# A hybrid encoder trunk on eight cores: key and attention stages in one block, S5 outputs between key units, and a reordered input stage

**Trace summary.** One profiled execution on the slowest core, in us unless ns is written; L12 is line 12 of the kernel. 1 busy time (PEld: TensorE's weight loads), 2 busy tenths in 40 slices (PEclk: granted clock), 3 DMA queues, 4 the chain that ended last, 5 costly groups with the idle time before them and its releaser, 6 DMA issues. The chain is left out here.

```text
span 486.4 us, 7627 instructions; the slowest of 8 cores (477.3 to 486.4 us)
## 1 busy us (share of the span) xinstructions
PE 405.7 (83%) x3003; PEld 367.7 (76%) x3003; DVE 341.9 (70%) x697; ACT 209.9 (43%) x378; POOL 68.3 (14%) x73
## 2 busy tenths in 40 slices
PE   0898792876979998799699878999988779899777
PEld 0898792776979998799699645566777679889467
DVE  7764778895059999555556744799935998976790
ACT  5743401325640300444432414777533456647720
POOL 1000003300220030137532110111000220000000
PEclk9999897759889999799889997899998778888868
DMA  7984258833036020013200004010008555942021
GB/s 210 327 299 140 88 177 103 199 102 122 1 37 116 35 86 1 1 44 88 88 1 0 1 26 148 0 46 1 2 1 249 211 173 174 291 142 87 1 86 44
DMA packets 16852, 48.06 MB, mean 99 GB/s; under 512 B 5504, under 2 KB 6016, under 8 KB 16672
## 3 DMA queue, kind: packets, MB, share of 16 engines
q1 hardware_dynamic: 15472, 43.24, 28.6%
q0 software_dynamic: 768, 2.16, 3.4%
q10 hardware_dynamic: 576, 2.16, 1.3%
HBM read 43.69 MB, written 2.69 MB: 95 GB/s over the span
## 5 line engine op out<-in xcount | busy, mean ns | idle before, releaser
L230 PE MATMUL wide<-x_hi,w_hi_a 128*128 128x352 f32 (+1 forms) x224 | 75.3, 336 | 30.4 <-DVE w_lo_a L216 30.4
L230 PE MATMUL wide<-x_lo,w_hi_a 128*128 128x352 f32 (+1 forms) x224 | 74.4, 332 | 0.0
L230 PE MATMUL wide<-x_hi,w_lo_a 128*128 128x352 f32 (+1 forms) x224 | 74.1, 331 | 0.0
L230 PEld LDWEIGHTS wide<-x_hi,w_hi_a 128*128 128x128 f32 x224 | 47.7, 213 | 31.3 <-DVE w_lo_a L216 17.8
L1139 DVE RECIPROCAL squares<-squares 128x352 f32<-128x352 f32 (+1 forms) x16 | 34.0, 2127 | 29.6 <-ACT squares L1027 29.6
L209 ACT ACTIVATE w_hi_a<-w_raw_a 128x1024 fp32r<-128x1024 f32 x32 | 33.2, 1048 | 42.1 <-DMA w_raw_a<-w_even 18.6
L230 PEld LDWEIGHTS wide<-x_hi,w_lo_a 128*128 128x128 f32 x224 | 47.8, 214 | 0.0
L230 PEld LDWEIGHTS wide<-x_lo,w_hi_a 128*128 128x128 f32 x224 | 47.8, 213 | 0.0
L216 POOL TENSOR_TENSOR w_lo_a<-w_raw_a,w_hi_a 128x1024 fp32r<-128x1024 f32 x13 | 31.2, 2409 | 70.5 <-ACT w_hi_a L209 70.5
L952 PE MATMUL wide<-w_hi_a,x_hi 128*128 128x256 f32 (+1 forms) x104 | 31.2, 300 | 7.7 <-DVE k_or_s L1035 4.6
L216 DVE TENSOR_TENSOR w_lo_a<-w_raw_a,w_hi_a 128x1024 fp32r<-128x1024 f32 x19 | 23.6, 1243 | 13.9 <-ACT w_hi_a L209 13.8
(11 more groups left out here) (366 smaller groups left out, 1097.8 us busy)
## 6 DMA issues: line engine op xcount, KB each, us to landing
w_raw_a<-w_even SPq DMA_DIRECT2D x24, 512.0 KB, 4.4
w_raw_b<-w_odd SPq DMA_DIRECT2D x12, 512.0 KB, 4.9
ca<-x_rows SPq DMA_DIRECT2D x8, 512.0 KB, 10.4
w_raw_a<-w_odd SPq DMA_DIRECT2D x6, 512.0 KB, 4.9
w_raw_b<-wo_odd SPq DMA_DIRECT2D x5, 512.0 KB, 4.0
x_ring<-x_cols SPq DMA_DIRECT2D x3, 704.0 KB, 9.5
k_or_s<-x_cols SPq DMA_DIRECT2D x3, 704.0 KB, 12.8
w_raw_a<-wo_even SPq DMA_DIRECT2D x4, 512.0 KB, 8.7
```

Of the source, the lines that this page charges most:

```text
L230: ins = nc.tensor.matmul(out, w[:, k], x[:, k, cols], start=(k == 0 and n == 0), stop=(k == KD - 1 and n == 2))
```

**Starting point.**

- median of 3 runs: 486.49 us (484.63 to 486.62)
- profiled execution: 488.13 us
- its span, slowest core (7): 486.4 us
- spans of the other cores: 477.3 to 482.7 us
- mean granted TensorE clock, core 7: 0.890
- PE busy: 405.7 us (83%)
- VectorE (DVE) busy: 341.9 us (70%)
- ScalarE (ACT) busy: 209.9 us (43%)
- GpSimd (POOL) busy: 68.3 us (14%)

**Task.**

```
z = _rmsnorm(h, norm_g) @ w_in
q, k, v, g_sb, u, g_ssm = jnp.split(z, ...)
q = _rmsnorm(q.reshape(..., SB_HEADS, HEAD_DIM), q_g)      # k the same
y_sb = _stick_breaking(q, k, v) * silu(g_sb)
    # z = q k / 8; tail = reversed cumulative sum of log_sigmoid(-z); w = exp(log_sigmoid(z) + tail)
y = gelu(_s5_scan(u, ...))
y = y * sigmoid(y @ w_glu + b_glu) * silu(g_ssm)
h = h + concatenate([y_sb, y]) @ w_out
```

**Modification.** It has four parts. (1) The key stage and the attention stage are written as five functions each, one per engine, and one block runs them one behind the other on each engine (`run_both`), so no barrier stands between. What the barrier kept apart is now kept apart by waits: `score(0)` and `score(1)` wait for the banks that the key stage used last (`left_by_keys`), and the scores of a pair for its `finished` keys. (2) The four `y` banks, their GELU, their transposes (now key `turn`), the clearing and the placing of the diagonal queries move into the key units; the buffers `yT`, `q_diagonal` and `q_meta` lie in `ca` and `u_query`, which the outputs have used up. (3) In the key units ScalarE takes the root of unit u-1 ahead of the squares of unit u. (4) In the input stage the loads, squares, keeps and S5 turns stand in another order.

```
+def run_both(nc, keys_part, attention_part):
+    with nc.Block() as block:
+        @block.sync
+        def _(sp):
+            keys_part[0](sp)
+            attention_part[0](sp)
...
 # input stage
-    order = [..., ("u", 2, 0), ("ms", 0), ("u", 2, 1), ("u", 0, 2), ("u", 1, 2),
-             ("ms", 1), ("u", 2, 2), ("u", 3, 0), ("ms", 2), ("u", 3, 1), ("u", 3, 2)]
+    order = [..., ("u", 2, 0), ("ms", 0), ("u", 2, 1), ("u", 0, 2), ("ms", 1),
+             ("u", 1, 2), ("u", 2, 2), ("ms", 2), ("u", 3, 0), ("u", 3, 1), ("u", 3, 2)]
             row(2)
+            row(3)
             piece(4)
             piece(5)
+            send_tiles(m, sp, 4)
+            row(4)
+            row(5)
             sp.dma_start(braw, a["b_states"]).then_inc(b_loaded, 16)
...
-            for t in range(3, NBLK):
+            send_tiles(m, sp, 5)
+            for t in range(6, NBLK):
                 row(t)
...
+            turn_inputs(0, 2)
             keep_u(0, 2)
             keep_u(1, 2)
             keep_u(2, 2)
             rest_tile(m, dve, TILE["gs1"])
-            turn_inputs(0, 4)
+            turn_inputs(2, 3)
             keep_u(3, 0)
+            turn_inputs(5, 2)
+            dve.nop().then_inc(ba_ready, 1)
             keep_u(3, 1)
-            turn_inputs(4, 3)
-            dve.nop().then_inc(ba_ready, 1)
             keep_u(3, 2)
...
-                if i < 3:
-                    turn_outputs(1 + 3 * i, min(3, TC - 3 * i))
+                if i % 2:
+                    turn_outputs(i, 2)
...
-            ring.wait_emptied(dve, index["z", 3])
 ...
             c.link(tt(diag, bc(m.ident[0:GC, 0:GC], 1, G), bc(dcol[0:GC], 2, GC), ALU.mult))
+            ring.wait_emptied(dve, index["z", 3])
             tt(m.zt[:, :, 0:GC], m.zt[:, :, 0:GC], diag, ALU.add)
 # key stage
+    first, YAT = NCHUNK, len(units) - 4
     for i in range(first, len(units) + 1):
         if i < len(units):
             order.append(("mm", i))
-        else:
-            order.append(("y", 0))
+        order += {YAT + 1: [("turn", 0), ("turn", 1)], YAT + 2: [("turn", 2), ("turn", 3)]}.get(i, [])
         if i > first:
             order.append(("ms", i - 1))
-    order += [("y", kk) for kk in range(1, 4)]
+        if i == YAT:
+            order += [("y", kk) for kk in range(4)]
...
+        for u in range(first + 1, len(units)):
+            act_order.remove(("ms", u - 1))
+            act_order.insert(act_order.index(("mm", u)), ("ms", u - 1))
+        for kk in (2, 3):
+            act_order.remove(("y", kk))
+            act_order.insert(act_order.index(("ms", YAT)), ("y", kk))
...
             for u in range(first + 1, len(units)):
                 keep(u)
+            if u == YAT + 1:
+                keep_turned(0)
+                keep_turned(1)
+            elif u == YAT + 2:
+                keep_turned(2)
+                keep_turned(3)
                 finish(u - 1)
+            if u == YAT + 2:
+                place_queries()
             finish(len(units) - 1)
 # attention stage
-            pe.wait_ge(q_placed, 2)
-            pe.wait_ge(masks_ready, 1)
+        pe.wait_ge(m.q_placed, 2)
             score(0)
-            for kk in range(4):
-                turn_rows(kk)
             score(1)
-            yring.wait_emptied(pe, yindex["y", 3])
+        pe.wait_ge(m.finished, pair_finished(NPAIR - 1))
+        left_by_keys(pe, (4, 5, 6, 7))
             score_edges()
...
-                if i == 0:
+            if i == 1:
                     break_edges()
```

More of the change, by code:

```diff
@@ new lines, in gpsimd_part @@
+    def gpsimd_part(pool):
+        pool.memset(vc[0], 0.0).then_inc(zeroed, 1)
+        for n in ("k0", "v2", "v3"):
+            rest_tile(m, pool, TILE[n])
+        pool.wait_ge(tree_done, 1)
+        pool.memset(vc[1], 0.0).then_inc(zeroed, 1)
+        rested = TILE["v3"] + 1
+        for u, (kind, p, c) in enumerate(units):
+            w = place(u)[1].stop - place(u)[1].start
+            pool.wait_ge(sq_rounded, u + 1)
+            if u >= 1:
+                ring.wait_filled(pool, index["ms", u - 1])
+            pool.tensor_tensor(squares_lo[:, 0:w], squares[u % 2][:, 0:w], squares_hi[u % 2][:, 0:w].bitcast(F32),
+                               ALU.subtract).then_inc(sq_split, 1)
+            while rested < NT0 and rested in rounded_after(u):
+                rest_tile(m, pool, rested)
+                rested += 1
+            if u == YAT + 1:
+                ring.wait_filled(pool, index["y", 3])
+                pool.memset(m.qd, 0.0).then_inc(cleared, 1)
+                pool.memset(m.qm, 0.0).then_inc(cleared, 1)
@@ L1481, in _ @@
-        @block.gpsimd
-        def _(pool):
-            pool.memset(qd, 0.0).then_inc(zeroed, 1)
-            pool.memset(qm, 0.0).then_inc(zeroed, 1)
-            for i in range(NREADY):
-                rest_tile(m, pool, NT0 + i)
+                    last = nc.tensor.matmul(into(p, h, k), m.vrow[:, b, HD * hh:HD * hh + HD],
+                                            wT[i % 2][:, b, HD * h:HD * h + HD], start=(k == 0 and b == 0), stop=False,
+                                            skip_group_check=True)
@@ new lines, in weigh, with weigh_edges @@
+            last.then_inc(weighed, 1)
+        def weigh_edges(p):
+            turns.wait_emptied(pe, tindex["e", p])
+            for h in range(2):
+                hh = 2 * p + h
+                v = m.vrow[0:EW, NBLK - 1, HD * hh:HD * hh + HD]
+                for k in range(3):
+                    nc.tensor.matmul(into(p, h, k), v, eT[0:EW, p, P * k + HD * h:P * k + HD * h + HD], start=False,
+                                     stop=True, skip_group_check=True)
+                last = nc.tensor.matmul(into(p, h, 3, META), v, mT[0:EW, EW * p + META * h:EW * p + META * h + META],
+                                        start=False, stop=True, skip_group_check=True)
+            last.then_inc(e_weighed, 1)
@@ new lines, in glu @@
+        def glu():
+            pe.wait_ge(glu_loaded, 16)
+            pe.wait_ge(opened, NTL - 1)
+            for mt in range(4):
+                o = BANK * (mt // 2) + NQ * (mt % 2)
+                for k in range(4):
+                    last = nc.tensor.matmul(zset[0][:, o:o + NQ], wglu[:, k, P * mt:P * mt + P], yT[:, k, :],
+                                            start=(k == 0), stop=(k == 3), skip_group_check=True)
+            last.then_inc(glu_summed, 1)
+        pe.wait_ge(m.q_placed, 2)
@@ new lines, in tensor_part @@
+        score(0)
+        score(1)
+        pe.wait_ge(m.finished, pair_finished(NPAIR - 1))
+        left_by_keys(pe, (4, 5, 6, 7))
+        score_edges()
+        for i in range(NTL + 2):
+            if i + 2 < NTL:
+                score(i + 2)
+            elif i + 2 == NTL:
+                glu()
+            if i < NTL:
+                turn(i)
+            if i >= 2 and (i - 2) % 3 == 2:
+                weigh_edges((i - 2) // 3)
+            if 0 <= i - 1 < NTL:
+                weigh(i - 1)
+                if (i - 1) % 3 == 2:
+                    turn_edges((i - 1) // 3)
@@ L1491, in odd_stage, with gpsimd_part @@
+    def gpsimd_part(pool):
+        for i in range(NREADY):
+            rest_tile(m, pool, NT0 + i)
+    return sync_part, gpsimd_part, tensor_part, scalar_part, vector_part
 def odd_stage(nc, m, a, area):
```

923 lines of the change are left out of this document (444 added, 479 removed).

**After the run.** Faster: a run takes 2.8% less time than it did.

The changed kernel took **471.79 us** (median of 4 runs, 470.88 to 473.27) against 485.62 for the kernel before beside it: ratio 0.972, 95% interval 0.9691 to 0.9749, so 13.8 us less. The forecast was 468.4, range 462 to 477. The sum behind it was 18.1 us, so part of it did not come.

The account below looks back on a forecast made before the run. No engine bounds throughout: VectorE limits input and attention, a five-step loop the later key units. Input 12.1, roots 6.0 and block 0 sum to 18.1; 488.1 less 18.1 and 1.6 gives 468.4 us, range 462 to 477.

Parts of the forecast that it names:

- Ahead of gs2: Input stage up to the rest of gs2: earlier squares and ones-products end that rest at 74.7 instead of 85.1, 10.4 us earlier.
- I give 8.1 to gb0: Input stage: gb0's tile, sent at 74.7 during the S5 gather, lands in 8.1 us, so its rest ends at 85.1.
- The first rival: Input stage: all six last weight tiles land in 8.1 us, leaving 7 us of gain there, 473.5 us in all; chance 0.17.
- The reference point: Terms counted against the profiled execution of 488.13 us, last gate kept at 116.24; 1.6 us taken off for the median.
- the input term: Input stage: last gate kept at 104.8 instead of 116.24, 11.4 us, plus 0.7 for the diagonal product, 12.1 in all.
- The loop: Second half of key stage: keep, square, round, root, reciprocal take 5.0 us per unit; roots ahead of squares leave PE's 4.4.
- The 6.0 us: Key units 3 to 12: unit 12 kept at 252.7 instead of 258.75 once roots go ahead of squares.
- Outputs and one block: From the keep of unit 12 to the second stick scan: 48.6 us against 48.55, counted as 0; barrier removed, new waits added.
- the 1.4 us that a drain would have cost: Outputs among key units: added root-table load counted at 1.28 us; with a drain, 2.66, so 1.4 us more.
- The clock rivals: PE at full clock across the stage change, 3.3 us more gain, chance 0.12; half clock over the outputs, 494 us, chance 0.05.

**Why the prediction was right, and where it was not.**

- **Ahead of gs2: right.** Third ones-product done at 52.2 (predicted 53.1), third-chunk keeps from 57.53 (58.4), gs2's rest done at 74.1 (74.7).
- **"I give 8.1 to gb0": the main miss.** It took 12.9 us, so its rest ended at 89.5 and not at 85.1. That is 4.4 of the 4.6 us by which the last gate (109.38) came later than 104.8. The 8.1 was the largest landing in the old order, where gb0's tile went out near the end of the gather; the change moved it into the middle. Delaying half the gather showed this. The input stage gave 5.5 us alone and 6.9 in the changed kernel's profile (key block on the median core), not 12.1. The first rival had said 7 us and 473.5, by slow tiles. It came nearer to this stage than the forecast did, though not all six tiles were slow: two were, and only gb0's was waited for.
- **The reference point.** Core 7 kept its last gate at 116.24; the median core at 114.9. Taking the slowest core's row flattered the input term by 1.4 us.
- **The loop: right in its mechanism, too large where it was placed.** Units 10 to 12 are 4.07 and 4.15 us apart (4.2 to 4.4 predicted). The 6.0 us were 3.7 to 4.8, since two gains stood behind GpSimd's rests. I had said that the query units are limited by weights; with the rests behind the gains the same stretch gives up to 6.6. From the key block to the second scan the changed kernel still gains 6.1 us, as if the 6.0 had come true. That is luck: on the median core 4.8 of it lies between units 3 and 12, and 1.3 lies behind unit 12, where I counted 0. It comes with the roots and without the block too (keep 12 to the scan is 47.5 us with input stage and roots, 48.8 before).
- **Outputs and one block: 0, right only beside the roots.** Idle before the last mean 4.32 us (3.7), scores slow at 3.33, keep 12 to the second scan 47.85 us (48.6; 47.5 on the median core). The added table load cost no drain: on ScalarE the root after the outputs starts 0.02 us behind its 1.28 us (270.91), so the 1.4 us that a drain would have cost did not come. What failed is treating the block as a term by itself. Without the roots it costs 3.7 us.
- **The clock rivals.** PE did not stay at its full clock across the seam (0.50 from 283.5 to 289.5), and the half clock did not spread over the outputs (1.00 from 266.5 to 277.5).
- **Sum.** Median core: 6.9 for the input stage and 6.1 from key block to second scan, 13.0; measured 12.2 to 13.8. The range held because it had been widened by the price of the first rival, and because what the loop lacked came back behind unit 12; the path through the input stage was priced 5 us too high.

**What to carry to other kernels.**

When work is moved earlier, look at what the DMA engines do at its *new* time: a landing time read in the old order is no bound (here 8.1 us became 12.9). Where VectorE and GpSimd both read from SBUF, compare an operation's longest duration with its usual one, and order the two engines' work. And test a part alone before crediting it: here one part was worth nothing with its partner and was a loss without it, and a wait of 2.5 us turned out to be free.

**What the hardware showed that was not expected.**

- A 512 KB tile sent in the middle of the gather landed after 12.9 us and the next after 12.3, with half the gather held back after 5.7 us each. In that stretch of the changed kernel the DMA engines are busy 0.91 of the time, at 159 GB/s, where between 283.5 and 289.5 us they moved more (176 GB/s) in 0.50 of the time:

```profile
66.00:88.00 22.00, 10.72 (x77) 10.37 (x76) 9.61 (x16) 3.57 (x4) 5.39 (x10) 0.78 0.91 159
```

- A gain of 0.58 us took 2.29 and 2.38 us beside a rest on GpSimd, while the rest kept its 2.4.
- At the change of stage PE's clock differed from core to core in one execution: with input stage and roots, core 2 was at 0.53, 0.50 and 0.50 for three stretches of 6 us, and core 1 at 0.72, 0.72 and 0.75; core 2's step took 3.4 us longer. Each of these figures is a mean over its stretch.
